# Three places for split weights in place of four, and six raw places in place of four

## The chip, the cores and the metric

One Trainium2 chip; the kernel is one program on all 8 cores. The metric is the device time in microseconds (us) of the slowest core, lower is better.

## What is computed

A two-layer hybrid transformer on 512 tokens and 16 meta tokens (width 1024, feed-forward width 2816, fp32). Cut to what matters:

```python
for l in range(2):
    h = h + 0.5 * swiglu(rms_norm(h, ffn1_norm[l]), ffn1_w_gate[l], ffn1_w_up[l], ffn1_w_down[l])
    hn = rms_norm(h, mix_norm[l])
    if l == 0:
        h = h + ab_mixer(hn, ...)    # 4 differential heads and 4 latent heads, causal, all tokens
    else:
        h = h + swa_mixer(hn, ...)   # 16 heads, window of 128 tokens and the meta tokens
    h = h + 0.5 * swiglu(rms_norm(h, ffn2_norm[l]), ffn2_w_gate[l], ffn2_w_up[l], ffn2_w_down[l])
return rms_norm(h, final_norm)[:, 128:]

def swiglu(x, w_gate, w_up, w_down):
    return (silu(x @ w_gate) * (x @ w_up)) @ w_down
```

## The kernel before

Each core owns 64 of the 512 tokens and computes all that these need, with no exchange between cores. The first feed-forward and the keys and values need all 528 tokens (the wide stages); after the first attention 208 tokens are enough (the near stages: 16 meta, 128 before its own, 64 own); from the window attention on only the 64 own tokens are left (the row stages).

**Split weights.** In the wide and near stages a product is made of three: high part of the weights times high part of x, high times low, low times high. Weights come in units of 128x1024 floats (512 KB; a few in the projections have 256 columns). SyncE loads a unit into a raw place. ScalarE copies it rounded into `w_hi` (`split_hi`, line 1160), VectorE subtracts that from the raw unit into `w_lo` (`split_lo`, line 1457), and TensorE multiplies: `all_tokens` (line 681, six matmuls for each block of 128 rows, eight blocks in a unit) in the wide stages, `near_tokens` (lines 689 and 691, two for each block) in the near ones. In the row stages the raw units themselves are the moving operand of `halves` (line 971), without a split.

**Places.** There are W_SLOTS places for `w_hi` and `w_lo`; unit u lies in place u % W_SLOTS, and `split_hi(u)` waits until TensorE has used unit u - W_SLOTS. In the wide stages raw unit u lies in raw place u % RAW_A, and its load waits for the low part of the unit that lay there. From the near stages on the ring has 18 further places (six held, five over `xg`, seven over the activations), from the row stages on 17 to 19 late ones, RAW_W of which lie over `w_hi` and `w_lo` and are free once the window stage has used its value tile. The unit plan (`plan`, lines 307 to 328) gives each unit its place at build time.

**Order of the splits.** ScalarE and VectorE each run one list in order. The splits are strewn into it by `splits.upto(x)`, which makes all splits up to unit x + W_SLOTS:

```python
def upto(self, u):
    while self.next < split_units and self.next - W_SLOTS <= u:
        self.split(self.next)
        self.next += 1
```

In a gate and up stage such a call stands behind each tile's share (lines 1192, 1207, 1557, 1569), in a down stage ahead of a tile and behind its residual (lines 1215, 1585, 1606, 1608), in the projections through `before`, which makes no split of the output projection. Those are made in the attention, at the beats of SPLITS_IN (lines 1305 and 1770), one at a beat. At the head of a near gate and up stage TensorE does seven blocks of tile 0, seven of tile 1, and then the eighth of each (lines 746 to 753), as the eighth normalised part of x comes last; each part comes from `residual_hi` on ScalarE and `residual_lo` on VectorE (line 1472), in the down stage before. GpSimd sums the squares (line 1975) and does two operations for each gated feature (lines 2013, 2015). SyncE issues all loads in one queue, in the order of the units (`load`, lines 607 to 631); the two small loads of the window stage stand ahead of the first unit over the split places.

Of the kernel before, what the change touches and what calls it, by code (L numbers as in the profile page):

```python
# [48 lines left out]

BEATS = 2 * (DH + MH) + 4  # L50

SPLITS_IN = {10: 1, 12: 2, 14: 3, 16: 4}
KEY_TILES = [(0, P), (P, P), (2 * P, P), (3 * P, P), (4 * P, META)]
Q_BLOCKS = [(0, P), (P, NEAR - P)]
SWA_KEYS = [(0, P), (P, NEAR - P)]
# [5 lines left out]

UNIT = D
BLOCKS = UNIT // P
W_SLOTS = 4
RAW_A, RAW_HELD = 4, 6
RAW_XG_REGION, RAW_ACT_REGION = 5, 7
RAW_MORE = RAW_HELD + RAW_XG_REGION + RAW_ACT_REGION

RAW_H1, RAW_AREA, RAW_W, RAW_H0, RAW_SWA = 2, 5, 8, 2, 4
RAW_EARLY = RAW_H1 + RAW_AREA  # L70
RAW_LATE = RAW_EARLY + RAW_W + RAW_H0 + RAW_SWA
OWN_PAIRS = NF // 2
# [259 lines left out]
def build(nc, x_t, w_gu, w_dn, w_ab, w_uq, w_ukv, w_abo, w_skv, w_sq, w_swo, w_gu3, w_dn3, params, row, consts,  # L332
# [12 lines left out]
    with ctx:  # L345
        cursor = [(nc.sbuf_base + 31) // 32 * 32]

        def place(name, shape, dt, at=None):
            n = int(np.prod(shape[1:])) * (2 if dt == BF16 else 4)
            offset = cursor[0] if at is None else at[0]  # L350
            end = (offset + n + 31) // 32 * 32
            if at is None:
                cursor[0] = end
            else:
                at[0] = end
            return nc.alloc_sbuf_tensor_at(name, shape, dt, offset=offset)
# [76 lines left out]
        at_w = cursor[0]  # L433
        w_hi = [place(f"w_hi{i}", [P, UNIT], F32R) for i in range(W_SLOTS)]
        w_lo = [place(f"w_lo{i}", [P, UNIT], F32R) for i in range(W_SLOTS)]

# [135 lines left out]
        def shaped(u):  # L572

            n = units[u]["width"]
            return raw_slots[units[u]["slot"]][:, 0:n], w_hi[u % W_SLOTS][:, 0:n], w_lo[u % W_SLOTS][:, 0:n]

# [97 lines left out]
        def _(pe):  # L674
            def all_tokens(pair, u, blk, x, start, stop):

                wh = w_hi[u % W_SLOTS][:, blk * P:(blk + 1) * P]
                wl = w_lo[u % W_SLOTS][:, blk * P:(blk + 1) * P]
                for n, (wt, part) in enumerate(((wh, 0), (wh, 1), (wl, 0))):
# [5 lines left out]
            def near_tokens(ps, u, blk, x, start, stop):  # L685

                wh = w_hi[u % W_SLOTS][:, blk * P:(blk + 1) * P]
                wl = w_lo[u % W_SLOTS][:, blk * P:(blk + 1) * P]
# [464 lines left out]
        def _(act):  # L1153
# [137 lines left out]
            def output_hi(hd):  # L1291
                if hd < DH:
                    act.wait_ge(o_normed, hd + 1)
                    act.activation(o_act[:, hd, 0, :], o_norm[:, 0:NEAR], ACT.Copy, scale=gain_sub[:, 0:1]
                                   ).then_inc(o_hi, 1)
                else:
                    act.wait_ge(pv_done, hd + 1)
                    act.activation(o_act[:, hd, 0, :], value_ps, ACT.Copy).then_inc(m_hi, 1)

            def attend():  # L1300
                for m in range(BEATS):
                    it = items[m] if m < len(items) else None
                    if m >= 5 and m % 2 == 1 and DH <= (m - 5) // 2 < HEADS:
                        output_hi((m - 5) // 2)
                    if m in SPLITS_IN:

                        splits.upto(proj.tiles[-1].last_unit - W_SLOTS + SPLITS_IN[m])
                    if it:
# [130 lines left out]
        def _(dve):  # L1439
# [293 lines left out]
            def probabilities(it, read):  # L1733

                nq, x0 = Q_BLOCKS[it["qb"]][1], it["sets"][0][0]
                e = e_buf[it["m"] % 2]
                dve.wait_ge(vec_step, read)
                if it["kind"] == "diff":
                    dve.scalar_tensor_tensor(out=e[0][0:nq, :], in0=e[0][0:nq, :], scalar=inv_sum[0:nq, x0:x0 + 1],
                                             in1=e[1][0:nq, :], op0=ALU.mult, op1=ALU.add).then_inc(prob_ready, 1)  # L1740
                else:
                    dve.tensor_scalar(e[0][0:nq, :], e[0][0:nq, :], inv_sum[0:nq, x0:x0 + 1], None, ALU.mult
                                      ).then_inc(prob_ready, 1)
# [15 lines left out]
            def attend():  # L1759
                for m in range(BEATS):  # L1760
# [3 lines left out]
                    if last:  # L1764
# [3 lines left out]
                        else:  # L1768
                            probabilities(last, done)
                    if m in SPLITS_IN:  # L1770

                        splits.upto(proj.tiles[-1].last_unit - W_SLOTS + SPLITS_IN[m])
                    if it:
# [412 lines left out]
```

## Time and profile before

| what | us |
|---|---|
| median of 2 runs | 1064.38 (1050.75 and 1078.0) |
| the profiled execution | 1049.04 |
| its span on the slowest core, core 5 | 1047.2 |
| the other cores' spans | 1032.6 to 1047.0 |
| TensorE matmuls busy | 1013.1 (97%) |
| VectorE busy | 606.5 (58%) |
| ScalarE busy | 419.6 (40%) |
| GpSimd busy | 157.7 (15%) |
| transfers, share of 16 engines on the main queue | 52.0% |

Times in the trace count from the start of the slowest core's span. The wide stages run to about 515, the attention from there to 590, the near stages to 931, the window attention to 957, and the row stages to the end. A matmul's end is modelled and overlaps the next one's start by some 0.16 us, so a unit is best measured from start to start.

### The profile page before, as it was taken

Reading aid. Unit: us, or ns where it says so; the run is one execution under the profiler, and the core shown is the slowest. Engines: PE = TensorE matmul, PEld = TensorE weight load, DVE = VectorE, ACT = ScalarE, POOL = GpSimd, SP = SyncE. Lnnn points to the kernel's source line nnn. Section 1 sums busy time; section 2 is a strip of 40 time slices with the busy share of each in tenths; the row PEclk is TensorE's granted clock in tenths of the full one; section 3 lists DMA queues with packets and bytes.
Section 4 is the critical chain, followed back from the end, with each engine's and each line's share of the span. In section 5 each row is a group of like instructions: output and inputs, shape, how many; then the busy total and the mean of one; then the engine's idle time right before and its main releaser. Section 6 shows DMA issues by size and latency. Waiting matters only on the chain.

```text
span 1047.2 us, 17886 instructions; the slowest of 8 cores (1032.6 to 1047.2 us)
## 1 busy us (share of the span) xinstructions
PE 1013.1 (97%) x7350; PEld 940.4 (90%) x7350; DVE 606.5 (58%) x914; ACT 419.6 (40%) x735; POOL 157.7 (15%) x167
## 2 busy tenths in 40 slices
PE   5999999999999999999899999999999999997998
PEld 5999999999999999999767889999999999974652
DVE  5554442344344566466675689778889779863000
ACT  5323231233232224133354466556566556643110
POOL 0010000000000222100001144124334224320000
PEclk9999999999999999999999999999999999998887
DMA  8523332333323222132301399977667778889990
GB/s 248 172 82 102 88 94 82 101 93 89 99 84 98 85 81 86 51 101 67 91 1 41 102 308 331 332 255 221 203 213 231 220 215 266 304 242 338 326 309 10
DMA packets 48321, 169.17 MB, mean 162 GB/s; under 512 B 5488, under 2 KB 7792, under 8 KB 48112
## 3 DMA queue, kind: packets, MB, share of 16 engines
q1 hardware_dynamic: 48096, 167.90, 52.0%
q8 instruction: 58, 0.95, 0.4%
q14 instruction: 23, 0.19, 0.1%
q10 hardware_dynamic: 144, 0.13, 0.0%
HBM read 167.75 MB, written 0.26 MB: 160 GB/s over the span
## 4 chain that ended last, share of the span: by engine, by line
PE 84%; issue 8%; DVE 5%; ACT 1%; DMA 1%; POOL 0%; SPq 0%; DVEq 0%; POOLq 0%; ACTq 0%
PE tile L681 43%; PE tile L689 22%; PE tile L691 10%; PE tile L971 2%; PE aux L912 1%; DVE w_lo L1457 1%; DMA x_in<-x_t 1%; PE tile L880 1%; PE aux L699 1%; PE aux L713 1%; PE aux L900 1%; DVE neg_max L1711 0%; DVE xg_near L1472 0%; PE aux L825 0%; PE aux L819 0%
## 5 line engine op out<-in xcount | busy, mean ns | idle before, releaser
L681 PE MATMUL tile<-xg,w_hi 128*128 128x264 f32 x1760 | 289.4, 287 | 11.3 <-DVE xg L1472 10.3
L681 PEld LDWEIGHTS tile<-xg,w_hi 128*128 128x128 f32 x1760 | 245.4, 190 | 12.2 <-issue 11.3
L1160 ACT ACTIVATE w_hi<-raw 128x1024 fp32r<-128x1024 f32 (+1 forms) x131 | 129.2, 988 | 301.0 <-PE tile L681 289.7
L689 PE MATMUL tile<-xg_near,w_hi 128*128 128x416 f32 x720 | 217.5, 367 | 2.1 <-DVE xg_near L1472 2.0
L691 PE MATMUL tile<-xg_near,w_lo 128*128 128x208 f32 x720 | 186.0, 258 | 0.0
L681 PE MATMUL tile<-xg,w_lo 128*128 128x264 f32 x880 | 177.7, 284 | 0.0
L1457 DVE TENSOR_TENSOR w_lo<-raw,w_hi 128x1024 fp32r<-128x1024 f32 (+1 forms) x131 | 155.2, 1185 | 29.4 <-ACT w_hi L1160 27.4
L689 PEld LDWEIGHTS tile<-xg_near,w_hi 128*128 128x128 f32 x720 | 134.9, 187 | 3.8 <-DVE xg_near L1472 3.1
L691 PEld LDWEIGHTS tile<-xg_near,w_lo 128*128 128x128 f32 x720 | 137.2, 191 | 0.0
L681 PEld LDWEIGHTS tile<-xg,w_lo 128*128 128x128 f32 x880 | 136.5, 189 | 0.0
L681 PE MATMUL tile<-act_all,w_hi 128*128 128x264 f32 x704 | 113.8, 283 | 0.0
L689 PE MATMUL tile<-act_near,w_hi 128*128 128x416 f32 x352 | 105.8, 367 | 0.0
L1457 DVE TENSOR_TENSOR w_lo<-raw_more,w_hi 128x1024 fp32r<-128x1024 f32 x72 | 97.5, 1354 | 6.9 <-ACT w_hi L1160 4.5
L681 PEld LDWEIGHTS tile<-act_all,w_hi 128*128 128x128 f32 x704 | 97.0, 188 | 0.0
L691 PE MATMUL tile<-act_near,w_lo 128*128 128x208 f32 x352 | 90.6, 257 | 0.0
L1160 ACT ACTIVATE w_hi<-raw_more 128x1024 fp32r<-128x1024 f32 x72 | 75.5, 1054 | 16.3 <-PE tile L691 16.0
L2015 POOL TENSOR_TENSOR act_near<-pn,act_near 128x208 fp32r<-128x208 f32 x44 | 60.6, 1376 | 69.5 <-ACT act_near L1182 69.5
L681 PE MATMUL tile<-act_all,w_lo 128*128 128x264 f32 x352 | 70.8, 282 | 0.0
L691 PEld LDWEIGHTS tile<-act_near,w_lo 128*128 128x128 f32 x352 | 67.1, 191 | 0.0
L689 PEld LDWEIGHTS tile<-act_near,w_hi 128*128 128x128 f32 x352 | 66.0, 187 | 0.4
L1574 DVE TENSOR_TENSOR row<-tile,rbc 128x528 f32<-128x528 f32 x21 | 14.9, 708 | 68.2 <-PE tile L681 68.2
L681 PEld LDWEIGHTS tile<-act_all,w_lo 128*128 128x128 f32 x352 | 54.2, 188 | 0.0
(288 smaller groups left out, 1203.3 us busy)
## 6 DMA issues: line engine op xcount, KB each, us to landing
raw<-w_gu SPq DMA_DIRECT2D x64, 512.0 KB, 4.2
raw_more<-w_gu SPq DMA_DIRECT2D x61, 512.0 KB, 5.9
raw_more<-w_dn SPq DMA_DIRECT2D x34, 512.0 KB, 5.5
raw<-w_dn SPq DMA_DIRECT2D x32, 512.0 KB, 4.1
raw_held<-w_gu SPq DMA_DIRECT2D x30, 512.0 KB, 7.7
raw<-w_ab SPq DMA_DIRECT2D x17, 512.0 KB, 3.7
raw_held<-w_dn SPq DMA_DIRECT2D x12, 512.0 KB, 11.9
raw<-w_abo SPq DMA_DIRECT2D x8, 512.0 KB, 3.9
```

The source lines that it names most:

```text
L681: mm = pe.matmul(pair[:, bank, 0:HALF_T], wt, x[:, part, bank * HALF_T:(bank + 1) * HALF_T], start=start and n == 0, stop=stop and n == 2)
L689: pe.matmul(ps[:, 0:2 * NEAR].rearrange("p (c n) -> p c n", c=2), wh, x[:, :, 0:NEAR], start=start, stop=False)
L691: return pe.matmul(ps[:, 0:NEAR], wl, x[:, 0, 0:NEAR], start=False, stop=stop)
L699: mm = pe.matmul(aux_ps[a % 2][0:width, 0, j:j + 1], r[:, t0:t0 + width], ones[:, 0:1], start=i == 0, stop=i == len(rows_in) - 1)
L713: mm = pe.matmul(aux_ps[a % 2][:, bank, col:col + width], rstd[0:width, j:j + 1].to_broadcast([width, P]), ident[0:width, 0:width], start= ...
L880: pe.matmul(cols, dq[hd][c][:, q0:q0 + nq], dk[hd][:, ks], start=True, stop=True)
L900: mm = pe.transpose(turn_ps[0:n, bank, col * P:col * P + nq], e_buf[it["m"] % 2][0][0:nq, t0:t0 + n], ident[0:nq, 0:nq])
L971: mm = pe.matmul(ps[64 * half:64 * half + OWN, 0:n].rearrange("p (a b) -> p a b", a=moving.shape[1]), stationary, moving, start=start, sto ...
L1160: act.activation(hi, raw, ACT.Copy).then_inc(hi_ready, 1)
L1457: dve.tensor_tensor(lo, raw, hi, ALU.subtract).then_inc(lo_ready, 1)
L1574: dve.tensor_tensor(as_wide(u_buf), wide(up), as_wide(rbc), ALU.mult).then_inc(tile_out, 1)
L2015: pool.tensor_tensor(act_near[:, i, 1, :], pn[:, :], act_near[:, i, 0, :], ALU.subtract).then_inc(act_lo_ready, 1)
```

## The change

It sets three constants and drops one beat. The split places take two units less, the raw places two more, the memory in sum is the same. Of the late places the share over the split places falls from eight to six. All uses of the constants follow.

```diff
-SPLITS_IN = {10: 1, 12: 2, 14: 3, 16: 4}
+SPLITS_IN = {10: 1, 12: 2, 14: 3}
...
-W_SLOTS = 4
-RAW_A, RAW_HELD = 4, 6
+W_SLOTS = 3
+RAW_A, RAW_HELD = 6, 6
...
-RAW_H1, RAW_AREA, RAW_W, RAW_H0, RAW_SWA = 2, 5, 8, 2, 4
+RAW_H1, RAW_AREA, RAW_W, RAW_H0, RAW_SWA = 2, 5, 6, 2, 4
```

## Rows read from the trace of the kernel before

**Rows 1.** The head of the page: span, instructions, the cores' spans.
```profile
span 1047.2 us, 17886 instructions; the slowest of 8 cores (1032.6 to 1047.2 us)
```

**Rows 2.** Waits, whole span: who waited for whom, us in total, times, longest.
```profile
ACT w_hi L1160 <- PE tile L681: 289.7, 77, 8.0
...
ACT w_hi L1160 <- DMA raw<-w_gu: 10.2, 2, 6.8
```

**Rows 3.** The chain that ended last, its longest piece: start, us, what.
```profile
39.39 364.85 PE tile L681 x3024
```

**Rows 4.** Timeline, 34 to 40: start, us, engine, line, operation, [idle before <-releaser].
```profile
38.54 0.70 DVE L1556 TENSOR_TENSOR row<-tile,rbc 128x528 f32<-128x528 f32 x1
...
35.08 1.05 ACT L1160 ACTIVATE w_hi<-raw 128x1024 fp32r<-128x1024 f32 x1
...
39.39 0.72 PE L681 MATMUL tile<-xg,w_hi 128*128 128x264 f32 x4 [0.59 <-DVE row L1556]
```

**Rows 5.** Timeline at the end of the projections, VectorE and TensorE.
```profile
502.33 0.43 DVE L1457 TENSOR_TENSOR w_lo<-raw,w_hi 128x256 fp32r<-128x256 f32 x1
...
503.52 0.36 PE L681 MATMUL tile<-xg,w_hi 128*128 128x264 f32 x1
```

**Rows 6.** Timeline at the attention's end, VectorE and TensorE.
```profile
582.79 1.23 DVE L1457 TENSOR_TENSOR w_lo<-raw,w_hi 128x1024 fp32r<-128x1024 f32 x1 [1.25 <-ACT w_hi L1160]
583.93 0.43 DVE L1752 SCALAR_TENSOR_TENSOR o_act<-pre,gain_sub,o_act 128x208 fp32r<-128x208 f32 x1
...
584.41 0.45 PE L689 MATMUL tile<-o_act,w_hi 128*128 128x416 f32 x1 [1.02 <-DVE o_act L1752]
```

**Rows 7.** Timeline in the middle of a near gate and up stage.
```profile
643.69 1.70 DVE L1457 TENSOR_TENSOR w_lo<-raw_more,w_hi 128x1024 fp32r<-128x1024 f32 x1
...
646.97 0.37 PE L689 MATMUL tile<-xg_near,w_hi 128*128 128x416 f32 x1
```

**Rows 8.** Timeline at the first near gate and up stage's start.
```profile
611.72 1.65 DVE L1457 TENSOR_TENSOR w_lo<-raw,w_hi 128x1024 fp32r<-128x1024 f32 x1
...
619.79 1.21 DVE L1457 TENSOR_TENSOR w_lo<-raw_held,w_hi 128x1024 fp32r<-128x1024 f32 x1
...
612.85 0.44 PE L689 MATMUL tile<-xg_near,w_hi 128*128 128x416 f32 x1
...
620.57 0.37 PE L689 MATMUL tile<-xg_near,w_hi 128*128 128x416 f32 x1
```

**Rows 9.** Timeline at the second near gate and up stage's start.
```profile
694.08 1.23 DVE L1457 TENSOR_TENSOR w_lo<-raw_more,w_hi 128x1024 fp32r<-128x1024 f32 x1 [0.40 <-ACT w_hi L1160]
...
694.95 0.37 PE L689 MATMUL tile<-xg_near,w_hi 128*128 128x416 f32 x1
```

**Rows 10.** Timeline at the third near gate and up stage's start.
```profile
766.73 1.66 DVE L1457 TENSOR_TENSOR w_lo<-raw,w_hi 128x1024 fp32r<-128x1024 f32 x1
...
766.94 0.37 PE L689 MATMUL tile<-xg_near,w_hi 128*128 128x416 f32 x1
...
771.33 0.45 PE L689 MATMUL tile<-xg_near,w_hi 128*128 128x416 f32 x1
```

**Rows 11.** Timeline at the window stage's start.
```profile
926.52 1.65 DVE L1457 TENSOR_TENSOR w_lo<-raw,w_hi 128x1024 fp32r<-128x1024 f32 x1
...
926.41 0.37 PE L689 MATMUL tile<-xg_near,w_hi 128*128 128x416 f32 x1
```

**Rows 12.** The last transfers: SyncE's issue, median us to landing, TensorE's use.
```profile
1000.20 3.25 SPq L628 DMA_DIRECT2D raw_h<-w_dn  x2
...
raw_h<-w_dn SPq DMA_DIRECT2D x2, 512.0 KB, 19.5
...
1039.06 0.71 PE L971 MATMUL tile<-raw_h,act_own 128*64 128x512 f32 x2
```

**Rows 13.** Windows: busy us and (instructions) by engine, PEclk, DMA share, GB/s; core 2, core 5.
```profile
970.00:1020.00 50.00, 50.00 (x392) 28.20 (x390) 2.39 (x6) 8.22 (x17) 0.00 (x0) 1.00 0.96 317
970.00:1020.00 50.00, 50.00 (x362) 29.57 (x358) 2.11 (x5) 8.42 (x17) 0.02 (x1) 0.81 0.98 323
```

## The prediction

> **What bounds the kernel now.** I read the page's heading first, then the waits of the whole span, then the chain, then the timeline of each engine around the places where a stage changes. The slowest core spans 1047.2 us and the fastest 1032.6 [rows 1]. In the wide stages ScalarE waits 77 times, 289.7 us together, for a place that TensorE has not finished, and only twice, 10.2 us, for a transfer [rows 2]: the transfers are ahead, the places of split weights are what holds ScalarE, and that costs nothing, since TensorE runs from 39.39 for 364.85 us without a break [rows 3]. Of this row one matmul is 364.85 / 3024 = 0.1207 us, and a unit of 48 is 5.8 us. In the near stages a unit takes 2.4 us: 11 units lie between the starts at 620.57 and 646.97 [rows 7, 8]. So TensorE is the bound in the wide and near stages, and the question is whether a unit's split still ends before TensorE wants it.
>
> **How I carry the trace over.** Every call `splits.upto(x)` splits up to x + W_SLOTS. With three places in place of four each call stands where it stood, but splits the unit one lower. So a unit's low part ends about when the next unit's ended before, and TensorE loses (end of the next unit's split) less (start of this unit), where this is above zero. It then starts about 0.05 us after the release, as it does at 584.41 after a VectorE operation that ends at 583.93 + 0.43 = 584.36 [rows 6]. Losses inside one stretch where VectorE lags are not added; the largest counts, because VectorE does not wait for TensorE there.
>
> **The parts.**
>
> Wide stages. A place is free one unit (5.8 us) later than before. A split takes about 1.05 us on ScalarE and 1.23 on VectorE, which is covered by the two units (11.6 us) that are left. Cost 0; without that cover it would be up to 2.3 us a unit.
>
> Start. Before TensorE's fifth unit at 39.39 VectorE makes two full splits, and TensorE is idle 0.59 us for the scaling at 38.54 that stands behind them [rows 4]. In the new order one of the two is left. It waits for the high part that runs 35.08 to 36.13, ends near 37.4, and the store of the activation and the scaling (0.70 each) follow, so TensorE starts near 38.8: **-0.6 us**, bounds -0.75 (the whole wait, with the pipeline's overlap) and 0.
>
> Projections. Here full and short units (1024 and 256 columns) alternate. At the tail VectorE makes a short split at 502.33 (0.43) and then the scaling (L1688) that frees the bank for TensorE's start at 503.52 [rows 5]. In its place comes a full split of 1.23: +0.8 at most. About half is regained, because the full split shortly before becomes a short one. I take **+0.4**, bounds 0 and four such places at 0.4 = 1.6; the three earlier ones have slack that I put at nothing.
>
> Attention. `SPLITS_IN` loses beat 16: the split at 582.79 stood on VectorE ahead of the output part at 583.93, and TensorE was idle 1.02 us for that part [rows 6]. Beats 10, 12 and 14 keep theirs. **-1.0 us**, bounds -1.2 and 0 (if the second wait of that beat, for the next high part, takes over). The unit is then split behind the first output tile, which is released in time by 0.06 us, and this cover is thin.
>
> Near gate and up, steady. The split at 643.69 ends at 645.39 and would now belong to the unit that TensorE starts at 646.97: 1.58 us are left [rows 7]. Cost 0. The 1.70 is a split beside GpSimd's work; one without it, as at 694.08, takes 1.23 [rows 9], so a meeting costs 0.5. The starts at 692 and 852 have no such meeting now; should the moved splits meet one there, it would be 2 x 0.5 = +1.0, which I leave to the range.
> The Trainium skill, SBUF — State Buffer, in its part on the shared port pair, says that a VectorE operation with two SBUF inputs and a GpSimd operation that reads SBUF lock each other out for a whole instruction. By that rule each meeting could cost GpSimd's whole operation and the sum would be some 1.5 us higher, not 1.0; the trace's splits grow by less than that.
>
> Near starts. At each start TensorE does seven blocks of the first two units, waits for the last normalised part, and goes on; then VectorE has its splits behind it.
> The start at 605: the split that begins at 611.72 ends at 613.37, and TensorE wants it at 612.85: 0.6. A few units on, 619.79 + 1.21 = 621.00 against 620.57: 0.5 more, as this piece follows TensorE and moves with it [rows 8]. **+1.1**.
> The start at 692: 694.08 + 1.23 = 695.31 against 694.95: **+0.4** [rows 9]; the start at 852 repeats it, **+0.5**. These two follow stages without a norm.
> The start at 767 follows a down stage in which VectorE lags. Here 766.73 + 1.66 = 768.39 against 766.94, so the first unit starts 1.5 late; its 14 blocks (4.2 us) end at 772.65, where before the last block started at 771.33: 1.3 [rows 10]. With 0.5 a few units on, as at 620: **+1.8**.
> The start at 926: 926.52 + 1.65 = 928.17 against 926.41: 1.8 [rows 11]. One further thing is new there: the last split of all moves ahead of the last tile's residual, 1.2 us on VectorE before the last normalised part; TensorE is then still in its 14 blocks, which covers it. **+1.8**; without the cover +3.0.
> Five starts: 1.1 + 0.4 + 0.5 + 1.8 + 1.8 = **+5.6**. Bounds: 0, if VectorE's and ScalarE's own order absorbs it, and a full unit each, 5 x 2.4 = 12.
>
> Raw ring. Four to six raw places in the wide stages, 22 to 24 in the near ones, and 8 to 6 of those over the split places, so 39 for the row stages as before. On SyncE's queue two more row units stand ahead of the two small loads of the window stage; the queue waits for the last near split anyway. The loads of units 4 and 5 no longer wait for a split; all transfers of x stand ahead of them in the same queue. For the tail this brings nothing: the last two transfers are issued at 1000.20, land 19.5 us later, near 1021, and TensorE wants them at 1039.06 [rows 12]. 18 us of cover. Value **0**, bounds -3.2 (two transfers of 1.6 us, estimated from 0.52 MB at the 323 GB/s of [rows 13]) and +0.5.
>
> Sum: -0.6 + 0.4 - 1.0 + 5.6 = **+4.4 us**. The profiled execution took 1049.04 us, so 1053.4, which I give as **1053.5**. The two runs shown are 1050.75 and 1078.0; their median 1064.38 is 15 above the profiled execution, and my sum stands beside the lower of the two.
>
> **Rivals.**
> - *The stalls are absorbed and the two gains stay.* VectorE has idle time in the non-norm stages, and the chain names its splits with small shares. Against: the pieces above are the very places where it has none. 1049.0 - 1.6 = 1047.4; with the ring's -3.2 as well 1044. Chance 0.13.
> - *The loss is larger: late splits recur.* After a start the margin does not come back, because ScalarE's high part also waits for the place, and ScalarE stands still with the next gate's low part behind it. Each near unit would then lose time. It decides where the 1.58 us of [rows 7] fall below zero; at 0.2 us for 134 near units it is +27 and 1076, **slower by over 2%**. At the bound of a full unit at each start it is 1049 + 12 - 1.6 + 1.6 = 1061. Against: each call splits only after the unit that frees its place was waited for anyway. Chance 0.12, a third of it beyond 2%.
> - *The tail's clock moves.* From 970 to 1020 the slowest core has a granted clock of 0.81 and 362 matmuls, core 2 has 1.00 and 392 [rows 13]; core 2 is 14.6 us shorter. If all cores kept 1.00, 1053.5 - 14.6 = 1039. Six of the eight are at the low value, and the change leaves that stretch's work as it is. Chance 0.04.
> - *The median falls between a short and a long run* as before's did: 1053.5 + 14 = 1067.5. No work behind it. Chance 0.1.
> - *The change does not do what it says*, a ring that ends up equal: the sizes sum to the same bytes, but places and units are counted from the constants, so it does. Chance under 0.01.
> My forecast has 0.6. The range 1046 to 1068 leaves out the far ends of each. Within 2% (what a measurement of this kernel can tell from no change) 0.90, slower 0.06, faster 0.04.
>
> **What would show it.** After: TensorE's start behind the fourth unit near 38.8; no split ahead of the output part near 583; TensorE idle on a low part just before the starts that answer to 613, 695, 767, 854 and 926, with 0.4 to 1.8 us, and a first near split that ends later than TensorE's last unit; the window stage about 4 us later in the span; the tail from there unchanged in length. Wrong would be: waits on splits in the middle of a gate and up stage, a transfer that ScalarE waits for in a near stage, or a tail that is shorter by more than 2 us at the same clock.

## The result, and the profile after

The changed kernel takes 1054.42 us (median of 20 runs), the kernel before 1050.75 (median of 19 runs taken beside them). The ratio is 1.0032, 95% interval 1.0024 to 1.0040: the change makes the kernel slower by 3.4 us. In some executions of most kernels half of the cores show a lower granted clock and take longer: the ratios leave these out, the medians hold them (in e7 they are ten of 13, median 1064.07). The 1064.38 that stood for the kernel before was the median of two runs, one of them long (1078.0); more runs bring it to 1050.75.

The profiled execution took 1054.55 us, before 1049.04: +5.5. The head of the changed kernel's page:

```profile
span 1052.7 us, 17887 instructions; the slowest of 8 cores (1036.0 to 1052.7 us)
...
PE 1015.8 (96%) x7350; PEld 939.7 (89%) x7350; DVE 607.4 (58%) x914; ACT 418.8 (40%) x735; POOL 155.9 (15%) x167
...
PE 80%; DVE 8%; issue 8%; ACT 2%; DMA 1%; POOL 0%; SPq 0%; DVEq 0%; POOLq 0%; ACTq 0%
PE tile L681 43%; PE tile L689 19%; PE tile L691 9%; DVE w_lo L1457 3%; PE tile L971 2%; PE aux L912 2%; DVE xg_near L1472 1%; DMA x_in<-x_t 1%; PE tile L880 1%; ACT w_hi L1160 1%; DVE h L1592 1%; PE aux L900 1%; PE aux L699 1%; PE aux L713 1%; DVE neg_max L1711 0%
```

The busy times and the counts are close to those of before (TensorE 1015.8 us for 1013.1). What has changed is the chain (the last two lines): VectorE's low part, line 1457, has 3% of it where it had 1%, and near matmuls (line 689) have 19% where they had 22%. The waits of the whole span (who waited for whom: us in total, times, longest) say the same:

```profile
ACT w_hi L1160 <- PE tile L681: 290.9, 78, 8.0
...
PEld tile L689 <- DVE w_lo L1457: 7.1, 11, 1.3
...
PE tile L689 <- DVE w_lo L1457: 4.4, 9, 1.0
...
ACT w_hi L1160 <- DMA raw<-w_gu: 2.9, 1, 2.9
```

In the wide stages ScalarE still waits for a place (290.9 us, harmless, as in [rows 2]), and its waits for transfers fell from 10.2 to 2.9 us. The near stages show eleven waits of the weight load for a low part. None is in the middle of a gate and up stage. Eight lie in the first six units of one (604.90 to 620.48, 695.37, 768.96, 782.46, 857.34), one at the window stage's first unit (931.25), and two, 753.77 and 915.99, at the sixth of a down stage's eleven units. TensorE's rows, from its timeline:

```profile
608.93 0.46 PE L689 MATMUL tile<-xg_near,w_hi 128*128 128x416 f32 x1 [1.02 <-DVE w_lo L1457]
...
620.48 0.46 PE L689 MATMUL tile<-xg_near,w_hi 128*128 128x416 f32 x1 [0.33 <-DVE w_lo L1457]
...
695.37 0.46 PE L689 MATMUL tile<-xg_near,w_hi 128*128 128x416 f32 x1 [0.24 <-DVE w_lo L1457]
...
753.77 0.46 PE L689 MATMUL tile<-act_near,w_hi 128*128 128x416 f32 x1 [0.56 <-DVE w_lo L1457]
...
768.96 0.46 PE L689 MATMUL tile<-xg_near,w_hi 128*128 128x416 f32 x1 [0.41 <-DVE w_lo L1457]
...
857.34 0.46 PE L689 MATMUL tile<-xg_near,w_hi 128*128 128x416 f32 x1 [0.24 <-DVE w_lo L1457]
...
915.99 0.46 PE L689 MATMUL tile<-act_near,w_hi 128*128 128x416 f32 x1 [0.80 <-DVE w_lo L1457]
...
931.25 0.46 PE L689 MATMUL tile<-xg_near,w_hi 128*128 128x416 f32 x1 [0.51 <-DVE w_lo L1457]
```

The first of 11 is at 604.90, the last at 931.25. Ahead of them, in the output projection, TensorE is tied to VectorE, though no matmul shows a wait above 0.05 us. VectorE takes 2.67 us for each unit (split, normalised part, sum and residual), TensorE 2.4, and from 594 on TensorE's units are 2.67 us apart too, each beginning just behind its split:

```profile
595.61 1.22 DVE L1457 TENSOR_TENSOR w_lo<-raw,w_hi 128x1024 fp32r<-128x1024 f32 x1
...
596.98 0.43 PE L689 MATMUL tile<-o_act,w_hi 128*128 128x416 f32 x1
```

By 604.90 this has cost 1.1 us. VectorE's pace there is the same before, but its splits were one unit further ahead; with halved low parts (e6, below) nothing is lost here. VectorE's rows beside two of the waits, and in the middle of a stage:

```profile
607.23 1.65 DVE L1457 TENSOR_TENSOR w_lo<-raw,w_hi 128x1024 fp32r<-128x1024 f32 x1
...
643.70 1.70 DVE L1457 TENSOR_TENSOR w_lo<-raw_more,w_hi 128x1024 fp32r<-128x1024 f32 x1
646.09 1.23 DVE L1457 TENSOR_TENSOR w_lo<-raw_more,w_hi 128x1024 fp32r<-128x1024 f32 x1
...
767.25 2.79 DVE L1457 TENSOR_TENSOR w_lo<-raw_more,w_hi 128x1024 fp32r<-128x1024 f32 x2
```

607.23 + 1.65 = 608.88, and TensorE goes on at 608.93, the 0.05 us that [rows 6] show. In the middle of the stage the split that begins at 643.70 ends at 645.40 for the unit that TensorE starts at 646.97: 1.57 us to spare, where [rows 7] gave 1.58. The start of TensorE's fifth unit and the attention's end, VectorE then TensorE:

```profile
36.36 1.22 DVE L1457 TENSOR_TENSOR w_lo<-raw,w_hi 128x1024 fp32r<-128x1024 f32 x1
37.50 0.70 DVE L1580 TENSOR_TENSOR act_all<-row,act_all 128x528 fp32r<-128x528 f32 x1
38.12 0.70 DVE L1556 TENSOR_TENSOR row<-tile,rbc 128x528 f32<-128x528 f32 x1
...
38.97 0.73 PE L681 MATMUL tile<-xg,w_hi 128*128 128x264 f32 x4
...
583.28 0.44 PE L689 MATMUL tile<-o_act,w_hi 128*128 128x416 f32 x1
```

One split is left ahead of the scaling at 38.12, where [rows 4] had two, and TensorE's row at 583.28 has no idle time before it, where [rows 6] had 1.02 us.

To sum the terms I take TensorE's first matmul on the same unit in two traces, counted from its fourth unit, kernel less before, on two cores with the same clock stretches. Only e2 has no such core, as shown below. Each column is the difference in us at that point:

| kernel, core | fifth unit | last units of projections | attention's end | after start 605 | after 692 | after 767 | after 852 | near stages' end |
|---|---|---|---|---|---|---|---|---|
| change, core 7 | -0.62 | -0.06 | -1.32 | -0.17 | +0.34 | +2.34 | +2.83 | **+4.77** |
| change again, other chip | -0.62 | -0.08 | -1.31 | -0.18 | +0.31 | +2.33 | +2.83 | +4.77 |
| e1, four raw places | -0.62 | -0.04 | -1.29 | -0.14 | +0.37 | +2.36 | +2.85 | +4.78 |
| e2, two raw places | +0.31 | +5.44 | +6.97 | +9.93 | +9.93 | +9.91 | +9.91 | +9.91 |
| e3, beat 16 to 18 | 0.00 | -0.01 | -1.24 | -1.26 | -1.26 | -1.26 | -1.26 | -1.26 |
| e4, start mended | -0.75 | -0.83 | -0.81 | -0.83 | -0.83 | -0.83 | -0.83 | -0.83 |
| e5, half low parts, four places | 0.00 | +0.07 | -0.46 | -3.26 | -3.26 | -3.55 | -3.55 | -3.55 |
| e6, half low parts, the change | -0.62 | -0.06 | -1.25 | -3.99 | -3.99 | -4.24 | -4.24 | -4.24 |
| e7, beats 14 and 16 to 18, start | -0.75 | -0.86 | -2.12 | -2.10 | -2.10 | -2.09 | -2.09 | -2.09 |
| e8, the change, beat 14 to 18 | -0.62 | -0.13 | -1.41 | -0.23 | +0.26 | +2.27 | +2.77 | +4.71 |
| e9, beat 16 to 18, start | -0.75 | -0.86 | -2.11 | -2.13 | -2.13 | -2.13 | -2.13 | -2.13 |
| e11, the change, beat 14 to 16 | -0.62 | -0.11 | -0.09 | +1.05 | +1.55 | +3.57 | +4.07 | +6.01 |
| before again | 0.00 | +0.06 | +0.09 | +0.08 | +0.08 | +0.06 | +0.06 | +0.06 |

The last line shows the error of such a row: 0.1 us. Core 7's span grew by 6.0 us, from 1046.7 to 1052.7: 4.7 of it up to the near stages' end, and most of the rest in the window stage, where this core's granted clock was 0.5 for 6.8 us in place of 3.4. On the other seven cores this stretch is as long after as before.

### The profile page after: what moved, and what is told of

Same layout as the page of the kernel before. It is cut to its first block, busy times and chain, and to the rows that moved or that the text cites. A ratio compares the mean times of both kernels' runs of the same rounds, so it can differ in the third digit from the quotient of the medians.

```text
span 1052.7 us, 17887 instructions; the slowest of 8 cores (1036.0 to 1052.7 us)
## 1 busy us (share of the span) xinstructions
PE 1015.8 (96%) x7350; PEld 939.7 (89%) x7350; DVE 607.4 (58%) x914; ACT 418.8 (40%) x735; POOL 155.9 (15%) x167
## 4 chain that ended last, share of the span: by engine, by line
PE 80%; DVE 8%; issue 8%; ACT 2%; DMA 1%; POOL 0%; SPq 0%; DVEq 0%; POOLq 0%; ACTq 0%
PE tile L681 43%; PE tile L689 19%; PE tile L691 9%; DVE w_lo L1457 3%; PE tile L971 2%; PE aux L912 2%; DVE xg_near L1472 1%; DMA x_in<-x_t 1%; PE tile L880 1%; ACT w_hi L1160 1%; DVE h L1592 1%; PE aux L900 1%; PE aux L699 1%; PE aux L713 1%; DVE neg_max L1711 0%
## 5 line engine op out<-in xcount | busy, mean ns | idle before, releaser
L1160 ACT ACTIVATE w_hi<-raw 128x1024 fp32r<-128x1024 f32 (+1 forms) x141 | 139.8, 993 | 309.8 <-PE tile L681 290.9
L1457 DVE TENSOR_TENSOR w_lo<-raw,w_hi 128x1024 fp32r<-128x1024 f32 (+1 forms) x141 | 165.6, 1176 | 31.8 <-ACT w_hi L1160 29.6
L1457 DVE TENSOR_TENSOR w_lo<-raw_more,w_hi 128x1024 fp32r<-128x1024 f32 x62 | 86.4, 1398 | 4.7 <-ACT w_hi L1160 2.5
L1160 ACT ACTIVATE w_hi<-raw_more 128x1024 fp32r<-128x1024 f32 x62 | 64.8, 1052 | 6.1 <-PE tile L691 6.0
```

Of the source, the lines that this page charges most:

```text
L1160: act.activation(hi, raw, ACT.Copy).then_inc(hi_ready, 1)
L1457: dve.tensor_tensor(lo, raw, hi, ALU.subtract).then_inc(lo_ready, 1)
```

## The experiments

They ran in three groups, each on one chip with the kernel before beside it: e1 to e4 (before 1038.40), e5 to e8 (1052.08), e9 to e12 (1038.47). Every time is set against the before of its own group.

**e1: the raw places alone.** On the changed kernel:

```diff
-RAW_A, RAW_HELD = 6, 6
+RAW_A, RAW_HELD = 4, 6
```

> The changed kernel with its split part alone: three split places, but four raw places as before (22 in the near ring, six late ones over the split places, 37 in sum). My theory: the raw ring carries nothing, so this takes what the changed kernel takes, 1.0032 of the kernel before (+3.4 us), within 0.5 us; TensorE idles on low parts at the same starts (613, 695, 767, 857, 931). Rival, the ring pays for a part of the split's loss: this is 1 to 3 us slower than the changed kernel, about 1.005.

Measured: 1041.68 us, ratio 1.0033 (1.0020 to 1.0046), and the trace of the change to within 0.05 us at every point of the table. The two further raw places are worth nothing, as [rows 2] let one expect, and the start's -0.62 is there with four of them, so it is not the loads of units 4 and 5.

**e2: how few raw places do.** On the kernel before:

```diff
-RAW_A, RAW_HELD = 4, 6
+RAW_A, RAW_HELD = 2, 6
```

> The kernel before (four split places) with two raw places less than it had: two in the wide stages, 20 in the near ring. My theory: transfers are ahead by far, the ratio to the kernel before is 1.000 within 0.001, and ScalarE waits for a transfer only at the very start. Rival, depth of the raw ring matters: 1.002 to 1.01, with ScalarE waiting for transfers in the wide stages or a tail that is some 3 us longer.

Measured: 1049.47, ratio 1.0110 (1.0093 to 1.0127). The expectation of 1.000 missed. With two places ScalarE's waits for transfers on the slowest core, core 1, 10.2 us in [rows 2], are:

```profile
ACT w_hi L1160 <- DMA raw<-w_gu: 23.5, 8, 8.9
...
ACT w_hi L1160 <- DMA raw<-w_ab: 10.7, 5, 3.9
...
ACT w_hi L1160 <- DMA raw<-w_abo: 3.0, 2, 2.2
...
ACT w_hi L1160 <- DMA raw<-w_ukv: 0.6, 1, 0.6
...
ACT w_hi L1160 <- DMA raw_held<-w_gu: 0.4, 1, 0.4
```

They sum to 38.2. The table's row is core 0, where TensorE loses 9.9 us. Not all of it is waiting: behind the longest new waits (2.67 us before 508.11, 2.46 before 616.31) the granted clock falls to 0.5 for 3.4 us, at 509.4 and at 618.6, and so it does near both times on all eight cores. Each costs 1.5 us, as in the last projection unit, where the difference goes from 5.44 to 6.97 with no wait. So about 7 us are the transfers and 3 the clock. The ring does carry something below four places; between four and six it does not. Three were not tried.

**e3: the attention's split by itself.** On the kernel before:

```diff
-SPLITS_IN = {10: 1, 12: 2, 14: 3, 16: 4}
+SPLITS_IN = {10: 1, 12: 2, 14: 3, 18: 4}
```

> The kernel before with one edit: the fourth split of the attention moves from beat 16 to beat 18, where VectorE is idle for 4.8 us. My theory: the gain that the changed kernel has in the attention (1.25 us on core 7) was the place of that split and not the number of places, so this is about 1.0 to 1.2 us faster than the kernel before, ratio 0.999. Rival, the gain needs the split to be gone altogether: ratio 1.000, TensorE idle before its output part near 584 as before or before the next values.

Measured: 1035.52, ratio 0.9973 (0.9962 to 0.9984), -2.8 us. VectorE and TensorE at the attention's end, with the times of this core:

```profile
582.35 0.42 DVE L1752 SCALAR_TENSOR_TENSOR o_act<-pre,gain_sub,o_act 128x208 fp32r<-128x208 f32 x1
585.18 0.37 DVE L1756 TENSOR_TENSOR o_act<-aux,o_act 128x208 fp32r<-128x208 f32 x1 [2.41 <-ACT o_act L1298]
586.13 1.23 DVE L1457 TENSOR_TENSOR w_lo<-raw,w_hi 128x1024 fp32r<-128x1024 f32 x1 [0.57 <-ACT w_hi L1160]
...
584.08 0.43 PE L689 MATMUL tile<-o_act,w_hi 128*128 128x416 f32 x1
```

The split now begins at 586.13, behind the output part, and the 1.02 us of idle time is gone. The table has -1.24, and all of it lasts to the near stages' end. The attention's gain in the change is that of dropping beat 16, and four places can have it too. By the clock on the wall it brought 2.8, not 1.24; more on that below.

**e4: the start by itself.** On the kernel before, in VectorE's gate and up stage, so that no two low parts stand together ahead of the scaling:

```diff
-                    splits.upto(g.last_unit)
+                    if not (first and i == 0):
+                        splits.upto(g.last_unit)
...
-                        splits.upto(u.last_unit)
+                        splits.upto(u.last_unit - (bool(first) and i == 0))
```

> The kernel before with one edit at the start: VectorE makes the fifth unit's low part behind the first gated product, and the sixth one's only with the next tile, as the changed kernel does by having three places. My theory: TensorE's fifth unit starts near 38.8 to 39.0 in place of 39.4 to 39.6, the whole is 0.6 us faster, ratio 0.9994. Rival, the 0.6 us were the transfers of units 4 and 5 that no longer wait: ratio 1.000 and a start at 39.4 to 39.6.

Measured: 1038.25, ratio 0.9995 (0.9985 to 1.0005). With four raw places and four split places the gain is there, so it is the order of VectorE's work. The fourth and the fifth unit are 5.87 us apart in place of 6.62 on all eight cores: -0.75, which is the whole wait with the pipeline's overlap and the far bound of the prediction. The ratio's interval holds this small gain as well as nothing.

**e5 and e6: the low part at half its cost.** On the kernel before (e5) and on the changed one (e6), in VectorE's split from the output projection's units on; half of each low part is left as it was:

```diff
+                if u > proj.tiles[-1].last_unit:
+                    raw, hi, lo = raw[:, 0:UNIT // 2], hi[:, 0:UNIT // 2], lo[:, 0:UNIT // 2]
```

> The kernel before (four split places), but from the output projection on VectorE makes only the first half (512 columns) of each low part; the other half keeps old values, so the result is left wrong there. VectorE's split takes about 0.65 us in place of 1.23. My theory: near stages hardly gain, since TensorE is the bound; at the stage starts with a norm VectorE's lag shrinks, 1 to 3 us in all. It is the base for the next kernel.

> The changed kernel (three split places, six raw places) with the same halved low parts from the output projection on; the result is left wrong there. My theory: the loss at the starts (5.9 us on core 7 between the two traces) is VectorE's split that ends after TensorE wants it; with half the work per split it ends 0.6 us and more earlier, so the loss falls to 0 to 1.5 us and what stays of the change are its two gains and 0.5 us in the projections: this kernel takes as long as the one with four places and halved low parts, between 1.4 us less and 0.5 us more. Rival, ScalarE's wait for the place sets the start of each split and the loss stays: 3 to 5 us more than that kernel.

Measured: e5 1046.96, ratio 0.9979 (0.9944 to 1.0014); e6 1047.66, ratio 0.9956 (0.9935 to 0.9976). In e6 no near matmul waits for a low part; of the change's rows for line 689 none is left, and only the wide stages keep theirs (the waits of core 1; the edit moved line 1457 to 1459):

```profile
PEld tile L681 <- DVE w_lo L1459: 1.3, 2, 1.1
```

At the near stages' end three places stand 4.77 us behind four with whole low parts, and 0.7 us ahead of them with halved ones (-4.24 against -3.55). From the attention's end on, the third place costs 6.1 us with whole low parts and 0.1 with halved ones. So what the third place costs at the starts is VectorE's lateness with the low part, and neither ScalarE's wait for a place nor the transfers.

**e7, e8 and e9: can the late splits move further?** All in SPLITS_IN, e7 and e9 with e4's edit on four places, e8 on the change:

```diff
e7 -SPLITS_IN = {10: 1, 12: 2, 14: 3, 16: 4}
e7 +SPLITS_IN = {10: 1, 12: 2, 18: 4}
e8 -SPLITS_IN = {10: 1, 12: 2, 14: 3}
e8 +SPLITS_IN = {10: 1, 12: 2, 18: 3}
e9 -SPLITS_IN = {10: 1, 12: 2, 14: 3, 16: 4}
e9 +SPLITS_IN = {10: 1, 12: 2, 14: 3, 18: 4}
```

> The kernel before with three edits and all four places: both the third and the fourth split of the attention at beat 18 (beats 14 and 16 have none), and the start's two low parts apart as in the experiment on the start. My theory: the gains add, 1.2 + about 1 for the other beat + 0.6, so 2 to 3 us faster than the kernel before, ratio 0.9975. Rival, two splits at beat 18 do not fit before the last values: 0.5 to 1 us.

> The changed kernel with the third split of the attention at beat 18 in place of 14. My theory: 1 us faster than the changed kernel, ratio 1.002 of the kernel before; and against the kernel before with its own splits moved and its start mended it is slower by the full loss of three places, 5 to 6 us, since both gains of the change are then on both sides. Rival, the gain of the places themselves is more than the order of the splits: the distance is 3.4 us or less.

> The kernel before, four places, with its two mends together: the fourth attention split at beat 18 and the start's two low parts apart. The order theory expects the two gains to add, 1.24 + 0.75 = 2.0 us in TensorE's starts up to the near stages and at the window stage's end: ratio about 0.998, 0.997 if the half-level clock stretch near 575 stays away as well. The rival, that the starts of the near stages give the early gain back, expects under 0.5 us at the window stage's end, ratio 0.9995 or more. Faster than both the kernel before and the change if the first holds.

Measured: e7 ratio 0.9976 (0.9961 to 0.9991), e8 1.0044 (1.0025 to 1.0062), e9 1033.93 and 0.9964 (0.9951 to 0.9977). Beat 14 brings nothing: e7 has the attention's -1.26 of e3, e8 that of the change, and e7 and e9 are the same to 0.05 us. I had expected a gain from it, and e8's near stages end where the change's do (4.71 against 4.77). e8 against e7 is the third place alone, with the best order of the splits on both sides: 6.8 us by TensorE's order and 7.1 by the ratios, where I had expected 5 to 6. e9 adds e3's and e4's gains as expected, -2.13 at the near stages' end, and is the kernel to keep: faster than before by 3.7 us and than the change by about 7.

**e10, e11 and e12: the kernel before and the change again, and the change with beat 16.** e10 and e12 alter nothing. e11, on the change:

```diff
-SPLITS_IN = {10: 1, 12: 2, 14: 3}
+SPLITS_IN = {10: 1, 12: 2, 16: 3}
```

> The kernel before against itself. Every theory expects a ratio of 1.000 within 0.001, which says how small a difference these comparisons tell. For the open point, why the change costs 4.7 us by the order of the trace and 3.4 by the ratio: if the split at beat 16 lets TensorE's clock fall to half near 575, one to three of the eight cores show a stretch at granted 0.5 there, as one core of the kernel before did; if that was chance, none does in either this profile or in that of the kernel with its third split at beat 16.

> The changed kernel with its third attention split at beat 16 in place of 14, so that VectorE's split again stands ahead of the last output part. The order theory expects the attention's gain of 1.25 us gone: TensorE's first output projection unit 1.25 later than in the change, the near starts as in the change, the window stage's end 4.7 + 1.25 = 6.0 later than before, ratio about 1.0055, and more if the half-level clock stretch near 575 comes back with it. If the gain came from something else than this split's place, the result is the change's: 4.7 and 1.003 to 1.004.

> The changed kernel unaltered, beside the others on one chip. Every theory expects the window stage's end 4.7 us later than before on cores with the same clock, and a ratio of 1.003 to 1.0045; it is the base for the kernel with beat 16, which should lie 0.001 to 0.002 above it, and for the open point: no core with granted 0.5 near 575.

Measured: e10 1037.07, ratio 0.9995 (0.9984 to 1.0006); e12 1041.92, ratio 1.0034 (1.0022 to 1.0046); e11 1043.65, ratio 1.0054 (1.0039 to 1.0068). A split at beat 16 takes the attention's gain back, -0.09 in the table for -1.31, and the starts cost what they cost in the change: 6.01 at the near stages' end, 1.24 more. By the ratios it is 2 us more. In its profile the clock also falls near 612 on seven of eight cores, which it does in no other kernel with three split places.

## Why the prediction was right and where it was wrong

**The step that failed is the base.** The sum is +4.4 us against the profiled execution, a slower kernel; but it was given as 1053.5 us beside a shown median of 1064.38, so that as one number it stands 1% on the faster side. The text knew that 1078.0 pulled this median up and still let the two stand side by side, as "my sum stands beside the lower of the two". The 19 runs have the kernel before at 1050.75: the profiled execution was a good base for the sum, the median of two was none to compare with. The change is slower by 0.32%, and that sign should have been said in plain words: slower by about 0.4%, too little to be told at 2%. The rival that the median falls between a short and a long run (0.1) named the risk for the kernel after, while it sat in the kernel before.

**The terms**, predicted and measured from TensorE's starts (the table, differences of neighbouring columns):

| step | predicted | measured |
|---|---|---|
| wide stages | 0 | 0.0 |
| start, fifth unit | -0.6 | -0.62 |
| projections | +0.4 | +0.56 |
| attention, no split ahead of the output part | -1.0 | -1.26 |
| start 605 | +1.1 | +1.15 |
| start 692 | +0.4 | +0.51 |
| start 767 | +1.8 | +2.00 |
| start 852 | +0.5 | +0.49 |
| start 926 | +1.8 | +1.94 |
| sum | +4.4 | +4.77 |

The rule by which the trace was carried over, each call splits one unit lower and TensorE loses what the next unit's split was later than this unit's start, gave nine terms to within 0.3 us each. Where VectorE lags, the sizes are right and the places are not. Of the 2.0 us of the start at 767, 0.8 is lost at 753.77 already, in the down stage, and not at the stage's first unit, where I had put 1.3; of the 1.9 at 926, 1.1 is lost at 915.99. The start at 605 has its 1.15 by another path than the one I gave: 1.1 is lost in the output projection, by 604.90, for which the prediction has no term. The wait of 1.02 us at 608.93 then costs almost nothing, because the kernel before waits 1.19 us there for a normalised part. At 612.05, where it waits another 0.66, 0.7 is regained, and 0.5 is lost at 620.48. What is left of the first three is the 0.6 that the rule gives, as the largest lateness in a stretch where VectorE lags, and so the rule holds; the list of the places where TensorE would stand still did not. The rule looked for lateness at the starts of gate and up stages only. The cover of the last residual held (no further wait behind 931.25), and so did the steady stage's 1.58 us.

**The attention's second wait.** I had allowed for nothing being gained if the next high part took over. e3 and e11 exclude that: with and without beat 16 the difference is 1.2 us on three places and on four.

**The raw ring** was 0, with -3.2 as one bound; it is 0 (e1). The general view that goes with it, that transfers have slack in the wide stages, is true at four places and false at two (e2, +9.9 us, some 7 of it by waiting).

**The stalls absorbed** happened once, at 612.05, for 0.7 us; nothing else above 0.2 us is regained. **Late splits recur** happened in the output projection alone, at 0.27 us a unit for about four units: in the gate and up stage between 625 and 690 no near unit waits.

**The tail.** The slowest core's stretch from 970 to 1020 is as before, and the cores differ as they did. Windows, cores 0, 7 of the change (columns as in [rows 13]), and then core 2 of e1:

```profile
970.00:1020.00 50.00, 50.00 (x406) 29.50 (x406) 2.55 (x7) 8.69 (x18) 0.55 (x1) 1.00 0.97 322
...
970.00:1020.00 50.00, 48.98 (x360) 30.23 (x362) 3.24 (x9) 8.46 (x19) 0.55 (x1) 0.81 1.00 332
```

```profile
970.00:1020.00 50.00, 49.55 (x410) 29.99 (x412) 3.23 (x9) 8.70 (x19) 0.55 (x1) 1.00 1.01 326
```

On the two chips of e1 to e4 and e9 to e12 all eight cores have 1.00 there, and the kernel before is 12 us shorter there (1038.40 for 1050.75). That is the rival of the moving clock; it moves with the chip, not with the change.

**Why the ratios move less or more than the order.** By TensorE's order the change costs 4.8 us, by the ratios 3.4 to 3.5; likewise e3 gains 1.2 by order and 2.8 by the ratio, e9 2.1 and 3.7. In each the kernel before seems 1.3 to 1.6 us worse than its order. All of these lack the split at beat 16; e4 and e11, which have it, agree with their order (-0.8 and -0.5, +6.0 and +5.6). Against that, e7 (-2.1 and -2.5), e8 (+4.7 and +4.6) and e6 (-4.2 and -4.6) agree too, without it, though on the chip whose tail runs at 0.81 and with intervals of 1.6 us and more to each side; e5's interval, 3.7 us to each side, tells nothing here. One thing of about that size is in the traces: a stretch at granted 0.5, that is 1.2 GHz, behind the idle 1.02 us at the attention's end. In the profile of the kernel before it is on core 3, and not on core 5. Windows of core 3 and then of core 5 from 584 to 589 (the middle columns are busy us and instructions, then PEclk):

```profile
584.00:589.00 5.00, 3.98 (x21) 3.39 (x21) 1.87 (x3) 1.31 (x4) 0.00 (x0) 0.83 0.42 103
...
584.00:589.00 5.00, 4.59 (x27) 4.08 (x27) 0.66 (x3) 0.26 (x2) 0.00 (x0) 1.00 0.38 107
```

Core 5 of e11 has it too, where core 3 of e11 has not:

```profile
584.00:589.00 5.00, 4.64 (x20) 4.53 (x21) 0.61 (x2) 0.20 (x1) 0.00 (x0) 0.66 0.39 107
...
584.00:589.00 5.00, 4.94 (x29) 4.17 (x28) 0.38 (x1) 0.34 (x1) 0.00 (x0) 1.00 0.37 99
```

In e11 the core with the stretch loses 1.6 us at that point that the other does not. With a split at beat 16 it is on 4 of 48 cores profiled (the kernel before, e2, e4, e5, e10, e11), without one on 0 of 64 (the change, e1, e3, e6, e7, e8, e9, e12). The profiles alone are too few to tell, and e10, the kernel before again, has it on no core.

The mean granted clock of every core, known for each execution behind the ratios, goes further. One stretch of 3.4 us at 0.5 takes 1.7 / 1035 = 0.0016 from it. On the two chips whose tail runs at 1.00, 99 of 360 cores are at 0.992 or lower in kernels with beat 16 (before on both chips, e4, e10), and 9 of 208 without it (e1, e3, e9, e12); e2 and e11 have stretches of their own and are left out. At least one such core is in 41 of 45 executions with beat 16 and in 9 of 26 without. The slowest core has a mean clock of 0.992 in the first and 0.993 to 0.995 in the others. So dropping beat 16 saves, besides its 1.25 us, about one stretch on the slowest core in most executions, and that is the size of the 1.3 to 1.6 us. Where this stretch lies is known from profiles only: in e4 the two cores at 0.992, 1 and 7, are the two that have it, at 584.7 and 584.9. What decides on which cores it falls stays open.

## What to carry to other kernels

Name the base before the sum: where the shown median lies far from the profiled execution, give the forecast as a difference or say which of the two it is to be read against. When a ring of places gets one shorter, shift each producer's end by one unit in the trace of before and look for the first consumer of every stretch, output projection and down stages included. Take off what TensorE waits for at the same place already: here 0.7 us was regained that way, and all other losses added up. And undo a change part by part: here the two parts that gained (no split ahead of the last output part, one split in place of two at the start) did not need the shorter ring, and on four places they make the fastest kernel. Where a small difference on the slowest of eight cores does not match the order of one core's trace, compare the cores' mean granted clocks: one short stretch at the low level is worth as much as the whole effect.

## What the runs showed of the hardware

- A VectorE split and GpSimd's product of line 2013 hold each other up, and the one that starts first loses nothing. In the change, the product and then VectorE's split, from GpSimd's and VectorE's timelines:

```profile
643.68 0.63 POOL L2013 TENSOR_TENSOR pn<-pa,n_rbc 128x208 f32<-128x208 f32 x1 [0.67 <-DVE pa L1568]
643.70 1.70 DVE L1457 TENSOR_TENSOR w_lo<-raw_more,w_hi 128x1024 fp32r<-128x1024 f32 x1
...
621.24 1.55 POOL L2013 TENSOR_TENSOR pn<-pa,n_rbc 128x208 f32<-128x208 f32 x1 [0.31 <-DVE pa L1568]
621.08 1.21 DVE L1457 TENSOR_TENSOR w_lo<-raw_held,w_hi 128x1024 fp32r<-128x1024 f32 x1
```

  With GpSimd ahead by 0.02 us the product takes 0.63 and the split 1.70; with VectorE ahead by 0.16 us the split takes 1.21 and the product 1.55. The Trainium skill, SBUF — State Buffer, in its terms on the shared port pair, has the loser block for the other's full instruction. The trace agrees: the product loses 0.92 us and the split 0.47, each a little less than what the other still had to run (1.05 and 0.61).
- TensorE's granted clock fell to 0.5 (1.2 GHz) for 3.4 us on some cores and not on others at the same point of the same program, and each such stretch cost 1.5 to 1.6 us. It fell near 424 on five of eight cores before and on two after, with no idle time ahead of it but with 24 matmuls of one column (line 699, 421.21 to 423.8 on core 7 of before); near 587 as above, behind 1.02 us idle; in e11 near 612 on seven of eight cores, behind 0.42 and 1.02 us idle. The Trainium skill, TensorE: Matmul & The Clock Gate, Part 1, says that the array's default is the half rate and activity releases it; that these falls follow idle time or matmuls of one column agrees with this.
- In the tail all eight cores held 1.00 in each profile of e1 to e4 and of e9 to e12, while six to eight of eight were at 0.81, for 78 to 86 us, in those of before, of the change and of e5 to e8. With this the kernel before goes from 1038.40 to 1050.75, and in its own profile core 2, at 1.00, is 12.0 to 14.6 us shorter than the six at 0.81. It is larger than anything the change did.
